# Down bias of a mixture of experts: six plain f32 products on 32 rows in place of six f32r products on 96 rows of parts

**Trace summary.** One profiled execution on the slowest core, in us unless ns is written; L12 is line 12 of the kernel. 1 busy time (PEld: TensorE's weight loads), 2 busy tenths in 40 slices (PEclk: granted clock), 3 DMA queues, 4 the chain that ended last, 5 costly groups with the idle time before them and its releaser, 6 DMA issues.

```text
span 1219.0 us, 15054 instructions
## 1 busy us (share of the span) xinstructions
PE 1144.1 (94%) x6183; PEld 625.2 (51%) x6183; DVE 473.6 (39%) x820; ACT 263.1 (22%) x437; POOL 29.9 (2%) x48
## 2 busy tenths in 40 slices
PE   9999999999999997998998979989988898999995
PEld 7998999987354432433343334324433343343332
DVE  5787875667423232222222222313223124132225
ACT  5656553302111111101110101101101011110113
POOL 0001012000000000000000000000000000000001
PEclk9999999999999998998998989989989899999998
DMA  9746554944999999999999999999999999999995
GB/s 362 286 165 226 177 171 157 382 162 160 410 427 410 417 429 430 431 430 432 431 437 431 433 431 431 430 430 431 432 431 437 431 433 430 431 431 426 427 427 199
DMA packets 27370, 453.63 MB, mean 372 GB/s; under 512 B 3405, under 2 KB 3533, under 8 KB 8376
## 3 DMA queue, kind: packets, MB, share of 16 engines
q1 hardware_dynamic: 17552, 271.88, 53.8%
q10 hardware_dynamic: 5840, 167.91, 32.0%
q0 software_dynamic: 3936, 13.25, 3.3%
HBM read 446.82 MB, written 6.31 MB: 372 GB/s over the span
## 4 chain that ended last, share of the span: by engine, by line
PE 70%; DMA 26%; DVE 2%; issue 1%; ACT 0%; DVEq 0%; SPq 0%; ACTq 0%
PE bank L1196 27%; DMA ring<-in_w_gu 18%; PE bank L798 13%; PE bank L1222 12%; DMA arena<-in_w_gu 5%; PE bank L1169 3%; PE bank L1246 3%; DMA ring<-in_w_last 3%; PE bank L864 2%; PE bank L897 1%; PE bank L876 1%; PE bank L1208 1%; PE bank L953 1%; PE bank L1179 1%; PE bank L956 1%
## 5 line engine op out<-in xcount | busy, mean ns | idle before, releaser
L1196 PE MATMUL bank<-ring,arena 128*64 128x512 f32 x1504 | 342.9, 611 | 38.2 <-DMA ring<-in_w_gu 37.9
L1196 PEld LDWEIGHTS bank<-ring,arena 128*64 128x64 f32 x1504 | 110.6, 140 | 247.4 <-issue 226.7
L1222 PE MATMUL bank<-ring,arena 128*64 128x512 f32 x752 | 171.3, 598 | 0.1
L798 PE MATMUL bank<-arena_r,ring_r 128*128 128x320 f32 x816 | 165.4, 311 | 0.0
L2233 DVE SCALAR_TENSOR_TENSOR arena_r<-bank,arena,arena_r 64x512 fp32r<-64x512 f32 x62 | 46.5, 749 | 271.8 <-ACT arena_r L1664 271.4
L1196 PE MATMUL bank<-arena 128*64 128x512 f32 x544 | 128.2, 625 | 18.4 <-DMA arena<-in_w_gu 18.4
L798 PEld LDWEIGHTS bank<-arena_r,ring_r 128*128 128x128 f32 x816 | 131.6, 188 | 3.0 <-issue 3.0
L2198 DVE COPY arena<-bank 128x512 f32<-128x512 f32 x32 | 22.1, 692 | 277.7 <-PE bank L1196 277.7
L1652 ACT ACTIVATE arena<-bank 128x512 f32<-128x512 f32 x32 | 19.1, 598 | 421.3 <-PE bank L1196 421.3
L1222 PEld LDWEIGHTS bank<-ring,arena 128*64 128x64 f32 x752 | 50.5, 137 | 93.0 <-issue 90.4
L1196 PEld LDWEIGHTS bank<-arena 128*64 128x64 f32 x544 | 39.0, 144 | 96.6 <-issue 76.6
(11 more groups left out here) (328 smaller groups left out, 947.8 us busy)
## 6 DMA issues: line engine op xcount, KB each, us to landing
ring<-in_w_gu SPq DMA_DIRECT2D x24, 4096.0 KB, 23.3
ring<-in_w_down ACTq DMA_DIRECT2D x15, 4096.0 KB, 24.5
ring<-in_w_gu ACTq DMA_DIRECT2D x15, 4096.0 KB, 32.1
ring<-in_w_gu SPq DMA_DIRECT2D x16, 2048.0 KB, 13.4
ring<-in_w_mix SPq DMA_DIRECT2D x31, 1024.0 KB, 6.0
arena<-in_w_gu SPq DMA_DIRECT2D x7, 4096.0 KB, 23.2
ring<-in_w_down SPq DMA_DIRECT2D x11, 2048.0 KB, 23.5
arena<-in_w_gu SPq DMA_DIRECT2D x10, 2048.0 KB, 12.4
```

The lines of the kernel that those rows point to most:

```text
L798: last = mm(o[:, 0:NT], w[a][:, c, f0:f0 + 128], rhs[b][:, c, :], start=c == 0 and a + b == 0, stop=c == chunks - 1 and a == 1)
L1196: last = mm(ex[i][side * CAP:(side + 1) * CAP, :], xgt[:, 2 * j + c, block * CAP:(block + 1) * CAP], w[:, c, i * D + side * 512:i * D + (s ...
L1222: last = mm(ex[4][side * CAP:(side + 1) * CAP, :], actt[:, 4 * j + c, :], w[:, c, side * 512:(side + 1) * 512], start=j == 0 and c == 0, s ...
```

**Timings so far.**

- median of 3 runs: 1220.83 us (1219.96 to 1222.6)
- profiled execution: 1220.94 us, span 1219.0 us
- TensorE (PE) busy: 1144.1 us, 94%
- VectorE (DVE) busy: 473.6 us, 39%
- ScalarE (ACT) busy: 263.1 us, 22%
- DMA: 453.63 MB, mean 372 GB/s
- chain that ended last: PE 70%, DMA 26%, DVE 2%

**Reference program.**

```python
N_EXPERTS = 32; TOP_K = 4; D_FF = D_MODEL = 1024
...
gate_w = jax.nn.softmax(top_v, axis=-1)
...
    act = (up + 1.0) * (gate * jax.nn.sigmoid(GLU_ALPHA * gate))
    return act @ w_down[e] + b_down[e]
...
y = jnp.zeros((M, D), jnp.float32).at[stok].add(sw[:, None] * res[dest].astype(jnp.float32))
```

**Patch.** The gate weights are no longer laid out three times and the biases are loaded once. The transpose gives 32 rows, VectorE copies them plainly, and `down_bias` multiplies f32 weights by f32 biases on 32 rows. The biases now land where their f32r parts were (columns `RES`), so their transfer waits for `oh1_ready`; the ScalarE copy and the VectorE subtractions are gone. The number of bias products stays six, each of 128 by 512.

```diff
--- before.py
+++ after.py
@@ -301,10 +301,8 @@
         wgk2 = ar_r[0:96, QE:QE + 512]
         lrt = ar_r[0:96, KE + 640:KE + 960]
         x_raw = x_alone[:, :].rearrange("p (c t) -> p c t", c=KC)
-        bdn_rows = ar[0:3 * NE, BDR:BDR + D]
-        bdn_parts = ar_r[0:3 * NE, RES:RES + D]
-        gw3 = reg(SLOT_T, 9 * NE, 3, 3)
-        gwt = ar_r[0:3 * NE, GWT:GWT + NT]
+        bdn_rows = ar[0:NE, RES:RES + D]
+        gwt = ar[0:NE, GWT:GWT + NT]
         bgu = reg(BGU, 512, 16)
         cols = reg(COLS, 42)
         dec = reg(DEC, 48, HEADS)
@@ -455,7 +453,6 @@
         parts_step = sem("parts_step")
         parts_ready = sem("parts_ready")
         ident_rows = sem("ident_rows")
-        bdn_made = sem("bdn_made")
         gw_step = sem("gw_step")
         res_high = sem("res_high")
         gathered = sem("gathered")
@@ -747,8 +744,8 @@
             pool.dma_start(ln1[1], ln1_b[0:1, :].broadcast_to([128, D])).then_inc(ln1_in, 16)
             pool.wait_ge(*full(("lg", 1)))
             pool.dma_start(lists, c_lists).then_inc(late_in, 16)
-            for i in range(3):
-                pool.dma_start(bdn_rows[i * NE:(i + 1) * NE, :], b_down[0, :, :]).then_inc(bdn_in, 16)
+            pool.wait_ge(oh1_ready, 1)
+            pool.dma_start(bdn_rows, b_down[0, :, :]).then_inc(bdn_in, 16)
             pool.dma_start(y[NS:NS + 1, 2, :], ln2_g[0:1, :]).then_inc(ln2_in, 16)
             pool.dma_start(y[NS + 32:NS + 33, 2, :], ln2_b[0:1, :]).then_inc(ln2_in, 16)
             pool.wait_ge(ln2_kept, 4)
@@ -1252,8 +1249,7 @@
                 pe.wait_ge(soft4, 4)
                 o = claim(("gwt",))
                 for t, (t0, n) in enumerate(TILES):
-                    last = nc.tensor.transpose(o[0:3 * NE, t0:t0 + n], gw3[0:n, t, :, :].rearrange("p a e -> p (a e)"),
-                                               ident[0:n, 0:n])
+                    last = nc.tensor.transpose(o[0:NE, t0:t0 + n], gw[0:n, t, :], ident[0:n, 0:n])
                 last.then_inc(full(("gwt",))[0], 1)
 
             def down_bias(part):
@@ -1261,13 +1257,13 @@
                 if part == 0:
                     released(5)
                     pe.wait_ge(gwt_ready, 1)
-                    pe.wait_ge(bdn_made, 2)
+                    pe.wait_ge(bdn_in, 16)
                 for i in range(3 * part, 3 * part + 3):
                     t0 = (0, 128, NT - 128)[i // 2]
                     f0 = i % 2 * 512
                     if i >= 3:
                         pe.wait_ge(yb_used, i - 2)
-                    mm(ex[5 + i % 3][:, :], gwt[:, t0:t0 + 128], bdn_parts[:, f0:f0 + 512],
+                    mm(ex[5 + i % 3][:, :], gwt[:, t0:t0 + 128], bdn_rows[:, f0:f0 + 512],
                        start=True, stop=True).then_inc(yb_full, 1)
 
             def spread_row(i):
@@ -1744,8 +1740,6 @@
                 act.wait_ge(gathered, half + 1)
                 A(xgt[:, 4 * half:4 * half + 4, 0:128], ex[2 + half][:, :].rearrange("p (c s) -> p c s", s=128),
                   ACT.Copy).then_inc(xgt_ready, 1)
-            act.wait_ge(bdn_in, 48)
-            A(bdn_parts, bdn_rows, ACT.Copy).then_inc(bdn_made, 1)
             keep_gate(0)
             quad_of_blocks(0, first=True)
             with act.Fori(1, 1 + PAIR_LOOPS) as quad:
@@ -2238,9 +2232,7 @@
             def keep_weights():
 
                 dve.wait_ge(*full(("gwt",)))
-                link(V.tensor_copy(gwt, bank(("gwt",))[0:3 * NE, 0:NT]))
-                V.tensor_tensor(gwt[2 * NE:, :], bank(("gwt",))[2 * NE:3 * NE, 0:NT], gwt[2 * NE:, :], ALU.subtract)\
-                    .then_inc(gwt_ready, 1)
+                V.tensor_copy(gwt, bank(("gwt",))[0:NE, 0:NT]).then_inc(gwt_ready, 1)
                 dve.wait_ge(gwt_ready, 1)
                 dve.sem_inc(freed(("gwt",)), 1)
 
@@ -2325,10 +2317,8 @@
             for t, (t0, n) in enumerate(TILES):
                 last = V.tensor_reduce(gw[0:n, t, :], oh[0:n, t, :, :].rearrange("p i e -> p e i"),
                                        mybir.AxisListType.X, ALU.add)
-            link(last)
-            for t, (t0, n) in enumerate(TILES):
-                last = V.tensor_copy(gw3[0:n, t, :, :], gw[0:n, t, :].unsqueeze(1).broadcast_to([n, 3, NE]))
             last.then_inc(soft4, 1)
+            dve.wait_ge(soft4, 4)
             for t, (t0, n) in enumerate(TILES):
                 last = V.tensor_copy(gw_parts[0][0:n, t, :], gw[0:n, t, :])
             for part in gw_parts:
@@ -2338,9 +2328,6 @@
             for t, (t0, n) in enumerate(TILES):
                 last = V.tensor_tensor(gw_parts[1][0:n, t, :], gw[0:n, t, :], gw_parts[0][0:n, t, :], ALU.subtract)
             last.then_inc(gw_step, 1)
-            dve.wait_ge(bdn_made, 1)
-            V.tensor_tensor(bdn_parts[NE:2 * NE, :], bdn_rows[NE:2 * NE, :], bdn_parts[NE:2 * NE, :], ALU.subtract)\
-                .then_inc(bdn_made, 1)
 
             dve.wait_ge(*full(("cnt",)))
             dve.wait_ge(late_in, 16 * (4 + B))
```

**Effect.** New time over old: 1.0038, so close to no change.

The changed kernel took 1226.16 us (median of 15 runs, 1223.87 to 1229.14), the kernel before 1222.14 us (15 runs, 1219.96 to 1224.02): ratio 1.0038, 95% interval 1.0031 to 1.0045, which is 4.0 us more. The time lies 0.36 us above the top of the range that was given. The profiled execution took 1227.33 us, its span is 1225.0 us, 6.0 us more than the one of before.

What follows compares the result with a forecast made beforehand. TensorE was taken to set the pace where the change acts, the DMA rings (432 GB/s) later; of 3.7 us more in the bias products, 3.5 us added to 1220.8 gave 1224.3 us, range 1220.5 to 1225.8.

Steps and rivals of the forecast that it cites:

- The sum foresaw 2.76 us: First block of experts: each group of three bias products takes 2.76 us, adding 1.87 us per group, 3.7 us in all.
- the copies, the subtraction and the two transfers saved: VectorE and ScalarE work and 256 KB of bias rows, ending well before the bias products: counted as nothing.
- a late TensorE starves the weight transfers: First block: the issue at 369.16 us slips 3.7 us, rings idle as much longer, and nearly all reaches the end.
- the dip at 369 us: At 369 to 372 us the DMA rings ran nearly dry, 115 and 66 GB/s, awaiting an issue that hung on TensorE.
- 1220.8 plus 3.5 is 1224.3 us: Whole kernel: base time 1220.8 us plus 3.5 us, nearly all of TensorE's 3.7 us delay, gives 1224.3 us.
- a TensorE that is 3.7 us late: First block of experts: the two groups of bias products, 1.87 us longer each, make TensorE 3.7 us late.

Runs made afterwards that it cites:

- the same small further edit to ScalarE's copies: Changed kernel, with ScalarE first copying the 32 slot-weight columns out of PSUM and picking its column from that copy: 1226.64 us, ratio 1.0040.

**Why the direction was right and the time was not.**

**The main cause.** A plain f32 product with 512 columns is two instructions and 0.85 us of TensorE where an f32r product takes about 0.22 us (32 of them stand in the chain with 7.02 us). The two groups of three bias products grew from 0.89 to 2.77 us each. That made TensorE late in a stretch where it still releases the weight transfers, the rings ran short behind it, and the kernel ended 4.0 us later. With the products put back to f32r, on the same 32 rows (high parts alone, the low part of the bias term left out), the kernel took 1221.32 us beside 1222.12 us for the kernel before, against 1226.16 us for the changed kernel beside 1222.14.

**Fewer rows bring nothing.** On 96 rows the plain f32 groups took 2.77 us as well, and the f32r groups took 0.89 us on 32 rows as on 96. The sum foresaw 2.76 us, from two f32 products on one row elsewhere in the kernel (1.91 us), and this term came out within 0.01 us. The Trainium skill says, in "FP8 and Floating Point Precision", section "TensorE Precision Notes", that true FP32 makes four passes through the array. The times of the changed kernel's trace agree: VectorE took up one product after the other at 333.45, 334.31 and 335.16 us, 0.85 us apart, close to four times the 0.22 us of an f32r product.

**The work taken away was off the path.** The prediction counted the copies, the subtraction and the two transfers saved as nothing. With VectorE's work and the two transfers still away, ScalarE's copy back and the products in f32r on 32 rows, the ratio was 0.9997 (0.9988 to 1.0006): nothing that shows. ScalarE's copy by itself was not tried.

**The delay isn't absorbed.** The prediction said that a late TensorE starves the weight transfers, which are saturated afterwards and can't make it up. That holds. With eighteen f32r products thrown in at the same place of the kernel before, the result thrown away, TensorE was 4.16 us late and the time rose by 3.9 us. In the 50 us from 330 us on, the rings moved 419 GB/s before, 382 with that filler and 370 with the changed kernel's products; from 460 to 1190 us each of these programs moved 431 GB/s. But the window that the prediction read for it, the dip at 369 us, was not where most was lost, and the lateness acted earlier: the changed kernel's rings ran short from 346 to 356 us (147 GB/s in the first two of these microseconds, 139 in the last two), where before they moved 416 to 426 GB/s in every five microseconds. There a pair of weight transfers, the second of which waits for the slot that TensorE frees with the down products behind the second bias group, was issued over 14.73 us, before over 9.28 us, 5.45 us longer. The rings were full there before, but what they had in hand lasted less than the delay.

**The step that failed is the sum "1220.8 plus 3.5 is 1224.3 us", in both of its terms, and with it the range up to 1225.8.** The base was one median of three runs; over 15 runs the kernel before took 1222.14 us, 1.3 us more, and a single run of it lay anywhere from 1219.96 to 1224.02. The increase was 4.0 us and not 3.5. Together that is the miss of 1.9 us. A range that reached only 1.5 us above the forecast left no room for the scatter of the base. More of the miss is thus the scatter of the base than the working: counted from the base that was used, the range allowed an increase of up to 5.0 us, and the measured 4.0 lies inside. The increase itself was forecast from a TensorE that is 3.7 us late, and it was later than that.

**A term that was left out.** The prediction put the clock of TensorE at nothing, without a word. It fell to 0.50 behind the second group of f32 products on 32 rows, in two profiles of two, and made 3.58 us of down products 5.28 us. TensorE was thus 5.46 us late and not 3.7. How much of it reaches the end isn't shown. The kernel with f32 on 96 rows kept its clock at 1.0 in its profile and still took 1226.28 us (6 runs), beside 1226.64 us (5 runs) for the changed kernel with the same small further edit to ScalarE's copies. That is 0.36 us, with ranges that overlap; the price of this fall in the end time stays open, and with it what share of the 4.0 us is the clock's.

**What was not tried.** That the same lateness would be swallowed later, where TensorE waits for weights (in the kernel before, 32.87 us of the chain from 449 us on are one such transfer), was not run. It rests on the profile only: the rings are full there and TensorE is not.

**What to carry to other kernels.**

Price a matmul by its columns and its type, not by its rows: here a contraction three times shorter saved nothing, and plain f32 took close to four times the TensorE time of f32r (0.85 and 0.22 us with 512 columns). In a kernel that is limited by transfers for most of its span, look for the stretch where transfers are still released by the compute engine: here 4.16 us of lateness there cost 3.9 us at the end, even though the engine waits for weights later. When the expected effect is a third of a per cent, forecast the increase, and widen the range by the scatter of the base, which a median of three hides.

**What the hardware showed that was not expected.**

In the changed kernel the granted clock fell while the trace shows TensorE busy all the time. By the share of each microsecond, it fell at about 341.6 us and was back at 345.0 us in one profile, and from 339.7 to 343.1 us in the other, each time behind the second group of plain f32 products on 32 rows. It stayed at 1.0 behind plain f32 on 96 rows, behind f32r on 32 rows (0.89 us groups) and behind the f32r filler on 128 rows, in one profile of each. In no other stretch of five microseconds from 0 to 455 us was it below 1.00 in any of the six profiles. Why the rows should matter is not shown.

The Trainium skill says, in "TensorE: Matmul & The Clock Gate", section "What's actually happening", that the clock has a half and a full rate and that the monitor sets it by how busy TensorE has been. The two levels agree with the 0.50 and 1.00 measured here. In these two profiles the clock fell although the engine shows no gap: with f32 on 32 of the 128 rows it did, with f32 on 96 rows it did not.

The first products of the kernel took 4.57 or 4.58 us in four of the profiles and 6.55 or 6.60 us in two, of kernels that are the same up to there, and the granted clock stands at 1.00 in both kinds. Of the 2 us between the two kinds 1.9 us are still there when the bias products start, 332.36 us in the one profile of the changed kernel and 330.50 in the other. They can't be found in the spans, which were 1225.0 us with the long start and 1225.4 us with the short one.
